# Value projections 512 weight columns at a time, in K halves over two banks, with another chunk order in attention

**Profiler page.** One profiled execution on the slowest core, in us unless ns is written; L12 is line 12 of the kernel. 1 busy time (PEld: TensorE's weight loads), 2 busy tenths in 40 slices (PEclk: granted clock), 3 DMA queues, 4 the chain that ended last, 5 costly groups with the idle time before them and its releaser, 6 DMA issues.

```text
span 853.5 us, 12729 instructions
## 1 busy us (share of the span) xinstructions
PE 829.9 (97%) x5093; PEld 736.3 (86%) x5093; DVE 571.7 (67%) x823; ACT 477.6 (56%) x676; POOL 2.1 (0%) x6
## 2 busy tenths in 40 slices
PE   6989899999999999999999999999999999999997
PEld 5988688888888899998788888888999999999886
DVE  5977866566544577775766665555657779887863
ACT  6699575444443566665754444435654756577441
POOL 0000000000000000000000000000000000000000
PEclk9999999999999999999999999999999999999999
DMA  8765748655566554443685565555554453443631
GB/s 278 212 184 176 242 143 281 206 182 179 196 195 191 157 178 128 140 148 104 208 253 177 176 193 183 191 187 181 173 173 138 140 168 117 132 148 119 207 119 50
DMA packets 124306, 148.31 MB, mean 174 GB/s; under 512 B 6216, under 2 KB 100952, under 8 KB 124120
## 3 DMA queue, kind: packets, MB, share of 16 engines
q1 hardware_dynamic: 122584, 144.73, 53.2%
q0 software_dynamic: 288, 1.05, 0.7%
q10 hardware_dynamic: 1376, 1.72, 0.6%
HBM read 146.41 MB, written 2.63 MB: 175 GB/s over the span
## 4 chain that ended last, share of the span: by engine, by line
PE 81%; DVE 8%; ACT 6%; DMA 3%; issue 2%; ACTq 0%; SPq 0%; DVEq 0%
PE bank L506 17%; PE bank L508 17%; PE bank L507 17%; PE bank L448 6%; PE bank L449 6%; PE bank L450 6%; DVE wlo L1497 3%; DMA raw<-in_lru_w_in 2%; PE bank L862 2%; PE bank L455 1%; ACT whi L982 1%; PE bank L456 1%; PE bank L457 1%; PE bank L656 1%; PE bank L515 1%
## 5 line engine op out<-in xcount | busy, mean ns | idle before, releaser
L1497 DVE TENSOR_TENSOR wlo<-raw,whi 128x1024 fp32r<-128x1024 f32 (+1 forms) x268 | 314.2, 1211 | 105.1 <-ACT whi L982 104.7
L982 ACT ACTIVATE whi<-raw 128x1024 fp32r<-128x1024 f32 (+1 forms) x268 | 268.9, 1048 | 179.8 <-PE bank L508 103.9
L448 PE MATMUL bank<-xhi,whi 128*128 128x256 f32 x576 | 165.2, 287 | 2.6 <-issue 2.6
L450 PE MATMUL bank<-xhi,wlo 128*128 128x256 f32 x576 | 162.9, 283 | 0.0
L449 PE MATMUL bank<-xlo,whi 128*128 128x256 f32 x576 | 162.9, 283 | 0.0
L506 PE MATMUL bank<-whi,xhi 128*128 128x512 f32 x384 | 151.9, 396 | 0.8 <-DVE xlo L1529 0.7
L508 PE MATMUL bank<-whi,xlo 128*128 128x512 f32 x384 | 149.9, 390 | 0.0
L507 PE MATMUL bank<-wlo,xhi 128*128 128x512 f32 x384 | 149.8, 390 | 0.0
L448 PEld LDWEIGHTS bank<-xhi,whi 128*128 128x128 f32 x576 | 110.3, 192 | 4.3 <-issue 3.7
L449 PEld LDWEIGHTS bank<-xlo,whi 128*128 128x128 f32 x576 | 110.4, 192 | 0.1
L450 PEld LDWEIGHTS bank<-xhi,wlo 128*128 128x128 f32 x576 | 110.4, 192 | 0.0
(11 more groups left out here) (312 smaller groups left out, 1176.2 us busy)
## 6 DMA issues: line engine op xcount, KB each, us to landing
raw<-in_ffn_w_in SPq DMA_DIRECT2D x176, 256.0 KB, 3.7
raw<-in_w_in SPq DMA_DIRECT2D x48, 512.0 KB, 4.4
raw<-in_ffn_w_out SPq DMA_DIRECT2D x44, 512.0 KB, 4.2
raw<-in_attn_w_qkv SPq DMA_DIRECT2D x24, 512.0 KB, 4.5
raw<-in_lru_w_in SPq DMA_DIRECT2D x14, 512.0 KB, 5.2
raw<-in_lru_w_out SPq DMA_DIRECT2D x8, 512.0 KB, 4.9
raw<-in_attn_w_o SPq DMA_DIRECT2D x8, 512.0 KB, 3.9
raw<-in_w_out SPq DMA_DIRECT2D x8, 512.0 KB, 4.5
```

The costliest lines, as they stand in the source:

```text
L448: nc.tensor.matmul(dst, wh, hi, start=start, stop=False, skip_group_check=shared)
L450: return nc.tensor.matmul(dst, wl, hi, start=False, stop=stop, skip_group_check=shared)
L982: nc.scalar.activation(whi[:, c % RING, part], raw[:, c % RAWS, part], ACT.Copy).then_inc(hi_done, 1)
L1497: nc.vector.tensor_tensor(wlo[:, c % RING, part], raw[:, c % RAWS, part], whi[:, c % RING, part].bitcast(F32), ALU.subtract).then_inc(lo_d ...
```

**Starting point.**

| | us |
|---|---|
| time, median of 3 (lowest to highest) | 856.74 (856.0 to 857.74) |
| the profiled execution's own time / its span | 855.25 / 853.5 |
| TensorE matmul busy (share of the span) | 829.9 (97%) |
| VectorE busy | 571.7 (67%) |
| ScalarE busy | 477.6 (56%) |
| granted TensorE clock, mean of the span | 0.997 |

**Reference program.**

```python
def stick_breaking_attention(x, w_qkv, w_o):            # 16 heads of 64
    qkv = jnp.einsum("bsd,de->bse", x, w_qkv).reshape(bsz, seq, 3, N_HEADS, HEAD_DIM)
    ...                                                  # q, k, v: heads first
        z = jnp.einsum("bhqd,bhkd->bhqk", qb, kb).astype(jnp.float32) * scale
        ...
        log_fail = jnp.where(strict, jax.nn.log_sigmoid(-z), 0.0)
        suffix = lax.cumsum(log_fail, axis=3, reverse=True) - log_fail
        weights = jnp.where(strict, jnp.exp(jax.nn.log_sigmoid(z) + suffix), 0.0)
        outs.append(jnp.einsum("bhqk,bhkd->bhqd", weights.astype(vb.dtype), vb))
    ...

def second_block(...):
    ...
        proj = xn @ w_in[i]                              # 1024 x 6144
        aq, ak, av, ag, bq, bf, bi, bg, gate_a, gate_b = jnp.split(proj, split_pts, axis=-1)
```

**Modification.** Each pair of value chunks (256 columns, all of K) becomes a pair of chunks of 512 columns and half of K each. A chunk of either kind is 1 MB. The two halves accumulate into two banks, one for each half of the tokens, and the banks are evicted after the second half. In attention the chunk order becomes q0 k0 v0 v0 q1 k1 q2 k2 v1 q3 v1 k3, and logits, suffix sums and weighted values are placed anew in it; the mixing block keeps its chunk order. ScalarE's and VectorE's loops of attention follow the same list, with the elementwise steps of a group at the chunks shown.

```diff
+QKV_ORDER = (("q", 0), ("k", 0), ("v", 0), ("v", 0), ("q", 1), ("k", 1), ("q", 2), ("k", 2), ("v", 1), ("q", 3),
+             ("v", 1), ("k", 3))
+QKV_BANK = (0, 1, 2, 2, 4, 5, 6, 7, 9, 8, 9, 11)
+KEYS_BANK = (1, 5, 7, 11)
+VALUES_BANK = (2, 9)
+MIX_WIDE = {4: (2, 0), 5: (2, 1), 10: (6, 0), 11: (6, 1)}
...
+            def values_wide(c, b, half, between=None):
+
+                for k in range(4):
+                    kk = 4 * half + k
+                    if k % 2 == 0:
+                        part_ready(c, k // 2 + 1)
+                    if between and k == 2:
+                        between()
+                    for a in range(2):
+                        if kk == 0:
+                            pe.wait_ge(banks_read, b + a + 1)
+                        last = product_wide(bank[(b + a) % 4][:, :], c % RING, k, xhi[:, kk, a * P:(a + 1) * P],
+                                            xlo[:, kk, a * P:(a + 1) * P], kk == 0, kk == DT - 1)
+                last.then_inc(chunk_done, 1)
...
             def logits(g):
 
-                pe.wait_ge(banks_read, b0 + 3 * g + 1 + 5)
+                pe.wait_ge(banks_read, b0 + KEYS_BANK[g] + 5)
...
-            for g in range(GROUPS):
-                for q in range(3):
-                    if g == 0 and q == 0:
-                        first_two(c0, b0, 2)
-                        factor_rows(0)
-                    elif g or q != 1:
-                        columns(None, c0 + 3 * g + q, b0 + 3 * g + q, xhi, xlo, tok=q == 2,
-                                between=(lambda g=g: weighted_values(g - 1)) if g and q == 2 else None)
-                    if g and q == 1:
-                        suffixes(g - 1)
-                logits(g)
+            first_two(c0, b0, 2)
+            factor_rows(0)
+            logits(0)
+            values_wide(c0 + 2, b0 + 2, 0)
+            values_wide(c0 + 3, b0 + 2, 1)
+            suffixes(0)
+            columns(None, c0 + 4, b0 + 4, xhi, xlo, between=lambda: weighted_values(0))
+            columns(None, c0 + 5, b0 + 5, xhi, xlo)
+            logits(1)
+            columns(None, c0 + 6, b0 + 6, xhi, xlo)
+            columns(None, c0 + 7, b0 + 7, xhi, xlo)
+            suffixes(1)
+            values_wide(c0 + 8, b0 + 9, 0, lambda: weighted_values(1))
+            logits(2)
+            columns(None, c0 + 9, b0 + 8, xhi, xlo)
+            values_wide(c0 + 10, b0 + 9, 1)
+            suffixes(2)
+            columns(None, c0 + 11, b0 + 11, xhi, xlo, between=lambda: weighted_values(2))
+            logits(3)
...
-                if c > 1:
-                    columns(None, c0 + c, b0 + c, xhi, xlo, tok=c in (4, 5, 10, 11))
+                if c in MIX_WIDE:
+                    half = MIX_WIDE[c][1]
+                    values_wide(c0 + c, b0 + c - half, half)
+                elif c > 1:
+                    columns(None, c0 + c, b0 + c, xhi, xlo)
...
+            for c in range(12):
+                kind, g = QKV_ORDER[c]
+                b = b0 + QKV_BANK[c]
+                if c in (2, 6, 9):
+                    logits_out((2, 6, 9).index(c))
+                if c in (3, 7, 10):
+                    neg_log_fail((3, 7, 10).index(c))
+                if c in (4, 8, 11):
+                    exponents((4, 8, 11).index(c))
+                ahead(c0 + c)
+                if c in (4, 8, 11):
+                    outputs((4, 8, 11).index(c))
+                if c == 0:
+                    factor_rows(0)
+                if kind == "q":
+                    dve.wait_ge(chunk_done, c0 + c + 5)
...
+                if kind == "k":
+                    evacuate(None, c0 + c, b, whole(ka[:, g % 2]))
+                if c in (3, 10):
+                    dve.wait_ge(chunk_done, c0 + c + 5)
+                    for m in range(2):
+                        nc.vector.tensor_scalar(va[:, :, m, :], bank[(b + m) % 4][:, :].rearrange("p (g n) -> p g n", g=2),
+                                                tok(2, m), None, ALU.mult).then_inc(banks_read, 1)
...
-            def token_values(c, dst, c_cols):
+            def token_values(c, dst):
                 dve.wait_ge(chunk_done, c0 + c + 5)
                 for m in range(2):
-                    ins = nc.vector.tensor_scalar(dst[:, m, c_cols:c_cols + S],
-                                                  bank[(b0 + c) % 4][:, m * S:(m + 1) * S],
-                                                  tok(5, m), None, ALU.mult)
-                ins.then_inc(banks_read, 1)
+                    nc.vector.tensor_scalar(dst[:, m, :], bank[(b0 + c - 1 + m) % 4][:, :], tok(5, m), None, ALU.mult)\
+                        .then_inc(banks_read, 1)
...
                 elif c < 6:
-                    token_values(c, mv, (c - 4) * S)
+                    if c == 5:
+                        token_values(c, mv)
```

More of the change, by code:

```diff
@@ L308, in build @@
         w_o = t["attn_w_o"][0].rearrange("(r k p) (c n) -> c r p k n", p=P, k=4, n=WIDE)
+        w_values = t["attn_w_qkv"][0].rearrange("(r k p) (q c n) -> q c r p k n", p=P, k=4, q=3, n=WIDE)[2]
+        w_mix_wide = t["w_in_2"][0].rearrange("(r k p) (c n) -> c r p k n", p=P, k=4, n=WIDE)
         w_mix = t["w_in_2"][0].rearrange("(k p) (c n) -> c p k n", p=P, n=S)
@@ L405, in _ @@
             ffn(0)
-            stage("qkv", lambda c: w_qkv[c % 3, c // 3])
+            stage("qkv", lambda c: w_values[QKV_ORDER[c][1], QKV_ORDER[:c].count(QKV_ORDER[c])]
+                  if QKV_ORDER[c][0] == "v" else w_qkv["qk".index(QKV_ORDER[c][0]), QKV_ORDER[c][1]])
             stage("attn_out", lambda c: w_o[OUT_ORDER[c]])
             ffn(1)
-            stage("mix_in", lambda c: w_mix[MIX_ORDER[c]])
+            stage("mix_in", lambda c: w_mix_wide[MIX_WIDE[c]] if c in MIX_WIDE else w_mix[MIX_ORDER[c]])
             stage("up_a", lambda c: w_up["w_up_a_2"][c])
@@ L450, in product @@
                 return nc.tensor.matmul(dst, wl, hi, start=False, stop=stop, skip_group_check=shared)
[L452 to L457, removed]
             def columns_part(c, b, hi, lo, k0, k1, ready, count, k_tiles=DT, cols=S):
@@ L479, in columns_first, with columns @@
                 columns_part(c, b, hi, lo, 0, k_tiles, ready, count, k_tiles, cols)
-            def columns(i, c, b, hi, lo, k_tiles=DT, cols=S, tok=False, between=None):
+            def columns(i, c, b, hi, lo, k_tiles=DT, cols=S, between=None):
                 part_ready(c, 1)
@@ L494, in columns @@
                             d = dst[:, m * S:(m + 1) * S]
[L495 to L500, removed]
+                            last = product(d, c % RING, k * cols + q * S + m * P, hi[:, k, :],
+                                           lo[:, k, :], **ends)
                 last.then_inc(chunk_done, 1)
@@ L747, in weighted_values @@
             def weighted_values(g):
-                if g == GROUPS - 1:
-                    pe.wait_ge(banks_read, b0 + 3 * g + 2 + 5)
+                pe.wait_ge(banks_read, b0 + VALUES_BANK[g // 2] + 1 + 5)
                 for n in range(4):
@@ L1295, in outputs @@
                 nc.scalar.activation(ohi[:, g, :], bank[4][:, :], ACT.Copy).then_inc(o_hi, 1)
[L1297 to L1306, removed]
+            for c in range(12):
+                    ahead(c0 + c)
+                    if c in (2, 6, 9):
+                        log_terms((2, 6, 9).index(c))
+                        fail_hi((2, 6, 9).index(c))
+                    if c in (4, 8, 11):
+                        weights((4, 8, 11).index(c))
+                        outputs((4, 8, 11).index(c))
+                    if c == 0:
                         nc.scalar.activation(suffix_r[:, :],
@@ new lines, in _ @@
+            for c in range(12):
+                kind, g = QKV_ORDER[c]
+                b = b0 + QKV_BANK[c]
+                if c in (2, 6, 9):
+                    logits_out((2, 6, 9).index(c))
[3 more added lines that the diff above has]
+                    exponents((4, 8, 11).index(c))
+                ahead(c0 + c)
+                if c in (4, 8, 11):
+                    outputs((4, 8, 11).index(c))
+                if c == 0:
+                    factor_rows(0)
+                if kind == "q":
+                    dve.wait_ge(chunk_done, c0 + c + 5)
+                    nc.vector.scalar_tensor_tensor(out=whole(qa[:, g % 2]), in0=bank[b % 4][:, :],
+                                                   scalar=0.125, in1=rs[:, :], op0=ALU.mult,
+                                                   op1=ALU.mult).then_inc(banks_read, 1)
+                if kind == "k":
[5 more added lines that the diff above has]
+                                                tok(2, m), None, ALU.mult).then_inc(banks_read, 1)
@@ L2134, in _ @@
                 elif c < 12:
-                    token_values(c, vb, (c - 10) * S)
+                    if c == 11:
+                        token_values(c, vb)
                 elif c < 14:
```

**After the run.** The edit cost 0.66% of the run time.

| | before | after |
|---|---|---|
| time, median of 7 runs each (lowest to highest), us | 856.76 (856.0 to 859.16) | 862.66 (861.64 to 867.69) |
| the profiled execution's span, us | 853.5 | 860.9 |
| granted TensorE clock, mean of the span | 0.997 | 0.994 |

The ratio is 1.0066, 95% interval 1.0049 to 1.0084: slower by 5.9 us.

A forecast was written before the change was run, and what follows sets the result against it. The prediction took TensorE to bound the stretch. From 856.74 us it took 2.6 for wide matmuls, added 4.5 for the first keys and 2.0 for two later groups: 860.7 us, between 857.6 and 863.2.

The forecast's parts named there:

- The wide value matmuls win 2.6 us: Eight value chunks, half of the gain in attention: 384 matmuls become 192 of double width, 2.6 us less.
- The first logits wait 4.5 us for the keys: Attention's start: TensorE stands idle from 305.84 until about 310.4 us, when VectorE has evicted the keys, 4.5 us more.
- Two later groups, whose logits follow their key chunk at once, wait 1.0 us each: Attention, logits of groups 1 and 3: handover, 0.68 us eviction and way back are exposed, estimated 1.0 us each.
- No further waits in suffix sums and weighted values: Attention: these keep two chunks, or over 2.7 us, ahead of them, so no further wait was expected there.
- A lower clock after the idle stretch: TensorE after its wait for the first keys: a possible lower clock, allowed for only in the range's upper end.

**Why the prediction was right, and which term it had too small.**

The main cause: the change puts attention's first logits straight behind the first key chunk, so TensorE stands idle for 4.6 us until VectorE has evicted the keys, and in that wait its clock falls to 1.2 GHz, which costs another 2.9 us. The prediction said slower, 860.7 us, within 857.6 to 863.2; measured were 862.66. Its mechanism of the wait was right; the clock it had at nothing.

- *The wide value matmuls win 2.6 us, by 0.24 us for two 256-column matmuls against 0.227 for one of 512.* Right. With wide chunks in the mixing block alone the kernel took 855.65 us beside 857.49, and the stretch that holds the mixing block became 1.3 us shorter, half of the 2.6. The other half, in attention, was not run by itself; in the changed kernel's trace the wide matmuls there follow one another after 0.227 us once the clock is back, the pace that the term goes by.
- *The first logits wait 4.5 us for the keys, because VectorE still does row factors, queries and a 2.35 us weight split ahead of them.* Right: 4.63 us. It follows VectorE's order: with the keys evicted ahead of the split, and nothing else changed, the wait was 2.36 us. And it is the call's place, not the wide chunks: the kernel before with only these logits moved forward had the same wait of 4.63 us and lost 6.2 us.
- *Two later groups, whose logits follow their key chunk at once, wait 1.0 us each.* Right: the last matmul of the second key chunk issues until 342.66 us and the logits start at 343.61, 0.95 later, and 0.94 for the fourth key chunk; the list of waits gives both together 1.5. No run removed these two by themselves.
- *No further waits in suffix sums and weighted values.* Right: TensorE's list of waits in attention names nothing but the keys.
- *A lower clock after the idle stretch, allowed for at the upper end of the range but left out of the sum.* This is the term that was mis-sized: at nought, where it measured 2.9 us. The granted clock was 0.50 from 310.7 us, late in the idle stretch, to 317.5. With matmuls that only fill the wait, the logits started just as late but the clock stayed at 1.00, and attention was 2.9 us shorter: 1.4 in the logits (1.61 instead of 3.02) and 1.5 in the nine wide matmuls behind them (2.17 instead of 3.69). The trace of before has no such wait in attention, but it does show the clock fall behind a shorter one ahead of it, which the prediction overlooked. At 100 us TensorE stands idle for 2.5 us, and shortly afterwards the clock is at 0.50 for 3.4 us (TensorE's timeline, then three stretches, the granted clock third from the end):

```profile
99.72 0.39 PE L508 MATMUL bank<-whi,a_ylo 128*128 128x512 f32 x1
102.43 0.66 PE L515 MATMUL bank<-const,h 128*128 128x128 f32 x4 [2.32 <-DVE h L1572]
```

```profile
102.40:103.50 1.10, 1.07 (x7) 0.99 (x8) 1.10 (x2) 1.10 (x2) 0.00 (x0) 1.00 0.75 220
103.60:106.90 3.30, 3.30 (x11) 2.66 (x10) 1.86 (x4) 1.41 (x5) 0.00 (x0) 0.50 0.85 266
107.00:111.00 4.00, 4.00 (x19) 3.29 (x18) 2.12 (x5) 2.42 (x8) 0.00 (x0) 1.00 0.35 115
```

By an estimate from these rows, half of 3.4 us, a term of about 1.7 us could have been put into the sum.

Attention's sum: 4.6 idle + 2.9 clock + 1.7 for the two handovers (0.95 each, less the 0.08 of such a change of work before), all three measured, - 1.3 for the wide matmuls by their pace = 7.9, against 8.0 in the traces. The mixing block gives 1.3 back, so 6.7 of the spans' difference of 7.4 is explained, and 0.7 lies ahead of the change's code. The medians differ by 5.9, interval 4.2 to 7.2, and 6.7 lies within it. The prediction's terms come to 3.9. With 6.7 the time would be 863.4, just above the range; that the measured 862.66 still lies inside owes something to chance, and to an upper end that had left 2.5 us for the clock.

The Trainium skill's page "TensorE: Matmul & The Clock Gate", in Part 1 (The HAM clock gate), says that the gate halves TensorE's clock by default and that activity releases it, with 426.7 ns from one 512-column matmul to the next at the low level. The trace agrees: 0.427 us in the stretch granted 0.51. At the high level the page has 215.7 ns; this case's float32r matmuls, each with a weight load of its own, follow after 227, and there the measurement decides.

**What to carry to other kernels.**

Before a consumer is moved up in TensorE's order, read on the other engine's timeline when its operand is evicted, and what stands ahead of that eviction: a chunk of matmuls between producer and consumer is what hides it. A wait costs more than its length if the clock falls in it or behind it, so price a long idle stretch with the slow stretch as well, and look for such a pair elsewhere in the trace of before; shortening the wait can save both. Here a halving of the wait from 4.6 to 2.4 us was worth 5.2 us of attention in the traces, and 4.2 by the medians, each beside the kernel before (5.9 us slower became 1.75).

**What was not expected of the hardware.**

Idle stretches of 4.63 us brought the clock to 1.2 GHz in both kernels that had one: at 310.7 us after the change, 0.5 us ahead of the first logits, and at 313.3 with the logits alone moved forward, 0.5 us behind their start. The 2.36 us stretch at the same place left it at 1.00 in its one profile. But the length of a stretch does not settle it: ahead of attention, where the code is the same, the trace of before has two idle stretches of 2.5 us, one ending at 63.97 us with the clock left at 1.00 and one ending at 102.43 with the fall shown above; after the change it is the other way round, with 2.6 us each, a fall at 64.9 us, shortly before the end of the first at 65.25, and none behind the second, which ends at 103.89. How much work then ran slowly differed: after the change the full pace was back by 317.9 us, 6.7 us after the first logits matmul, and with the logits alone moved forward by 316.84, 4.0 us after it, at about 1.4 us lost instead of 2.9 (attention 84.3 us there against 78.3, of which 4.6 are the wait). A 512-column matmul of these kernels costs 13 ns less than two of 256 (0.227 against 0.24 us), a small win beside one exposed wait.
